# Attention, pooling and both expert sums as one block, modulation folded into the norm, and one token tile's norm among the other tile's rows

### What is the reference?

```python
h = x * (1.0 + sc1) + sh1                     # sc, sh, g: modulation, from a condition vector
y = mixer(h)                                  # layer 0: latent attention, layer 1: pooling
x = layernorm(ALPHA * x + g1 * y)
x = layernorm(ALPHA * x + g2 * peer(x * (1.0 + sc2) + sh2))
```

### Which lines change?

- B and C become one block with one list of panels and one of tiles; the semaphores go on counting, and nothing is cleared in between. The first panels of the pooling layer wait for the last row in their slots.
- Modulation is folded into gain and bias of the norm (`fold`), so that ScalarE writes the modulated value straight from the norm; ALPHA times the plain norm (`scaled`) is written into `x3` beside other work (`kept_act`).
- The norms behind `wo` and `pout` take the running sums of the first block; the gate goes into VectorE's residual (`gated_residual`).
- The query statistics go ahead of the last `zi` tile. `zi` has 6 tiles for 7 and `uq` 12 for 16: ScalarE makes the swapped halves by copies of 64 or 32 partitions. The values of the last head are multiplied among `wo`.
- Two query tiles and two key scores (`first`) come before the other two, so that selection starts from them.
- The windows are taken from the widest down, each as its tiles are there.
- Gated add, norm and output of an expert sum go by halves of 128 tokens: tile 0's among the steps of tile 1, tile 1's behind the last step. For the second sum each half is written out by a transfer of its own.

The diff, cut to its core:

```diff
+BC_PANELS = B_PANELS + C_PANELS
+C_PANELS = ([("pin", 1), ("pin", 0), ("grp", 0), ("pout", 0), ("pout", 1)]
+            + [("pq", 4), ("pk", 1), ("pq", 5), ("pq", 6), ("pq", 7)])
...
+        def half_sums_pe(e, l, a):
+            n = TT * l + a
+            for f in range(4, KD):
+                e.pe.wait_ge(sem("half_centred"), KD * n + f + 1)
+                ins = nc.tensor.matmul(M[1][:, 0:P], ones[:, :], hxc[:, f, :], start=(f == 4), stop=(f == KD - 1))
+            ins.then_inc(sem("half_shift"), 1)
+            bank = e.bank("squares", n)
+            for f in range(KD):
+                e.pe.wait_ge(sem("half_sq"), KD * n + f + 1)
+                ins = nc.tensor.matmul(bank[:, 0:P], ones[:, :], hsq[:, f, :], start=(f == 0), stop=(f == KD - 1))
+            e.filled(ins, "squares", n)
...
+            w = e.panel("pq", 4 * l)
+            for k in range(KD):
+                pe.wait_ge(sem("hp_made"), KD * l + k + 1)
+                for i in range(2):
+                    query(w, i, k)
+            keys = e.panel("pk", l)
...
+            bank = e.bank("first", l)
+            for j in range(2):
+                ins = score_part(bank, j, j, 0)
+            e.filled(ins, "first", l)
+            for i in range(2, 4):
                 for k in range(KD):
+                    query(w, i, k)
             key_scores(0)
...
+                if 140 <= s < 148:
+                    half_turn_pe(e, rd, l, 0, s - 140)
+                if s == 156:
+                    half_centre_pe(pe, rd, l, 0)
+                if s == 168:
+                    half_sums_pe(e, l, 0)
...
+                if s0 == 136:
+                    half_close_act(act, l, 0)
+                if s0 == 164:
+                    half_squares_act(act, l, 0)
+                if s0 == 174:
+                    half_shift_act(act, l, 0)
+                if s0 == 180:
+                    half_root_act(act, rd, l, 0)
+                if s0 == 188:
+                    half_out_act(act, l, 0)
...
+                if s0 == 136:
+                    half_close_dve(dve, l, 0)
+                if s0 in (152, 154):
+                    for f in range(4 * (s0 - 152) // 2, 4 * (s0 - 150) // 2):
+                        half_add_dve(dve, rd, l, 0, f)
+                if s0 == 162:
+                    rd.full("ps", 8 * l + 7)
+                    half_centre_dve(dve, rd, l, 0)
+                if s0 == 178:
+                    half_shift_dve(dve, rd, l, 0)
+                if s0 == 184:
+                    half_scale_dve(dve, l, 0)
...
+                if s == 0:
+                    pool.wait_ge(sem("norm_out"), KD * (l + 2))
...
+                    if len(B_PANELS) <= j < len(B_PANELS) + SLOTS:
+                        sp.wait_ge(sem("row_used"), max(rows_b.last[("far", 2 * (j % SLOTS) + h)] for h in range(2)) + 1)
...
+                e.feature_tiles(w, "zi", 4, 1, KD, hh, 2 * T)
                 for f in range(3):
                     pe.wait_ge(sem("lsq_made"), f + 1)
                     ins = nc.tensor.matmul(M[0][:, 0:T], ones[:, :], sq[:, f, :], start=(f == 0), stop=(f == 2))
                 ins.then_inc(sem("rms_filled"), 1)
+                e.feature_tiles(w[:, KD * P:], "zi", 5, 1, KD, hh, 2 * T)
...
+                def mixed(k):
+                    if k == MH - 2:
+                        values(MH - 1)
+                    pe.wait_ge(sem("ox_read"), k + 1)
+
+                e.several_tiles(e.panel("wo", 0), "wo", range(4), KD, oxb, T, mixed)
+                w = e.panel("wo", 1)
+                e.feature_tiles(w, "wo", 4, 1, KD, oxb, T)
+                half_sum_pe(pe, 0)
+                e.feature_tiles(w[:, KD * P:], "wo", 5, 3, KD, oxb, T)
+                last_sums_pe(pe, 0)
+                peer_pe(e, rd, rows_b, 0)
+
+                order = (4, 5, 6, 7, 2, 3, 0, 1)
+                e.several_tiles(e.panel("pin", 1), "pin", range(4, 8), KD, hp, T,
+                                lambda k: pe.wait_ge(sem("hc_made"), KD + k + 1))
...
+                act.wait_ge(sem("fold_made"), 1)
+                folded_act(act, 0, 0, hh, "h_made")
...
+                for i in range(ROT):
+                    bank = rd.full("uq", i)
+                    nc.scalar.activation(qr[:, i, :], bank[:, 0:T], ACT.Copy).then_inc(sem("qr_made"), 1)
+                    for b in range(4):
+                        ins = nc.scalar.activation(qr[(b ^ 1) * SWAP:((b ^ 1) + 1) * SWAP, ROT + i, :],
+                                                   bank[b * SWAP:(b + 1) * SWAP, 0:T], ACT.Copy)
...
+                for g in (3, 2, 1, 0):
+                    w = WINDOWS[g]
```

More of the change, by code:

```diff
@@ L176, in __init__ @@
             last[place] = s
[L177 removed]
+        self.total, self.last = uses, last
 class Ring:
@@ L1214, in peer_act @@
+            ins = nc.scalar.activation(s12[:, 0, 0:256], rd.full("first", l)[:, 0:256], ACT.Copy)
+            rd.free(ins, "first", l)
+            kept()
+            for i in range(2, 4):
                 query(i)
@@ L1413, in values @@
                 def values(h):
+                    if h == 0:
+                        for i in range(8):
+                            rd.read_wait("vm", i)
                     for a in range(TT):
@@ L1457, in _ @@
                     rd.free(nc.scalar.activation(ckv[:, i, :], bank[:, :], ACT.Copy), "zi", 3 + i)
-                for i in range(2):
-                    rd.free(nc.scalar.activation(kr[:, i, :], rd.full("zi", 5 + i)[:, :], ACT.Copy), "zi", 5 + i)
                 act.wait_ge(sem("rms_filled"), 1)
```

689 lines of the change are left out of this document (382 added, 307 removed).

### What does the profiler show before the change?

The page is one execution under the profiler, slowest core; times in us unless marked ns, Lnnn a source line. Parts: engine busy times, 40 slices in busy tenths (PEclk is TensorE's granted clock), DMA queues, the critical chain, the costliest instruction groups (busy, mean ns, idle before and its releaser), DMA issues. The chain is left out here.

```text
span 2718.2 us, 24126 instructions
## 1 busy us (share of the span) xinstructions
PE 2340.5 (86%) x8160; PEld 1493.7 (55%) x8160; DVE 1510.1 (56%) x3573; ACT 718.8 (26%) x2050; POOL 578.5 (21%) x526
## 2 busy tenths in 40 slices
PE   8999999999999989988997777777788987777776
PEld 6688888877888876475443322222674433222223
DVE  3744632283454322435777777765336777777774
ACT  2322100122210012322333333322323333332333
POOL 0000000000000000003444454452004434434531
PEclk9999999999999999999999999999899999999999
DMA  7314686441448743117999999998439999999995
GB/s 288 124 74 174 231 309 234 179 151 63 186 155 322 274 158 128 62 63 299 421 421 413 422 416 410 422 417 344 186 124 392 421 421 420 418 418 416 415 418 233
DMA packets 92171, 777.42 MB, mean 286 GB/s; under 512 B 10256, under 2 KB 11408, under 8 KB 11664
## 3 DMA queue, kind: packets, MB, share of 16 engines
q0 software_dynamic: 73728, 536.90, 47.8%
q1 hardware_dynamic: 18320, 238.99, 23.2%
HBM read 774.80 MB, written 1.05 MB: 285 GB/s over the span
## 5 line engine op out<-in xcount | busy, mean ns | idle before, releaser
L1192 PE MATMUL misc<-arena 128*128 128x512 f32 x1216 | 576.6, 609 | 155.7 <-ACT arena L1252 112.5
L1313 POOL DMA_INDIRECT arena<-tables,arena x304 | 314.7, 1035 | 1112.7 <-DVE arena L1113 971.8
L1192 PE MATMUL misc<-weight_ring,arena 128*128 128x512 f32 x832 | 389.9, 607 | 124.1 <-ACT arena L1252 114.6
L1288 DVE CUSTOM_DVE_ANT_0 arena<-arena,memT 128x1024 f32<-128x1024 f32 x304 | 372.3, 1225 | 203.0 <-DMA arena<-tables,arena 167.9
L1192 PEld LDWEIGHTS misc<-arena 128*128 128x128 f32 x1216 | 219.8, 191 | 450.6 <-issue 257.6
L278 PE MATMUL tile<-xT,weight_ring 128*128 128x256 f32 x1792 | 388.6, 379 | 0.0
L278 PEld LDWEIGHTS tile<-xT,weight_ring 128*128 128x128 f32 x1792 | 340.3, 190 | 47.9 <-issue 1.8
L1313 POOL DMA_INDIRECT weight_ring<-tables,arena x208 | 260.8, 1254 | 423.8 <-DVE arena L1113 361.2
L1288 DVE CUSTOM_DVE_ANT_0 weight_ring<-weight_ring,memT 128x1024 f32<-128x1024 f32 x208 | 254.6, 1224 | 154.2 <-DMA weight_ring<-tables,arena 120.0
L1192 PEld LDWEIGHTS misc<-weight_ring,arena 128*128 128x128 f32 x832 | 149.5, 190 | 345.1 <-ACT arena L1252 187.3
L278 PE MATMUL tile<-arena,weight_ring 128*128 128x256 f32 (+1 forms) x1136 | 274.7, 404 | 21.7 <-DVE arena L1260 11.2
(11 more groups left out here) (232 smaller groups left out, 2051.8 us busy)
## 6 DMA issues: line engine op xcount, KB each, us to landing
weight_ring<-panels SPq DMA_DIRECT2D x110, 2048.0 KB, 7.9
arena<-tables,arena POOLq DMA_INDIRECT x304
weight_ring<-tables,arena POOLq DMA_INDIRECT x208
arena<-c_rows SPq DMA_DIRECT2D x2, 1024.0 KB, 21.2
cst<-consts SPq DMA_DIRECT2D x1, 1224.0 KB, 26.8
xT<-acts SPq DMA_DIRECT2D x1, 1024.0 KB, 4.8
memT<-acts SPq DMA_DIRECT2D x1, 1024.0 KB, 11.5
arena<-acts SPq DMA_DIRECT2D x1, 1024.0 KB, 6.5
```

Of the source, the lines that this page charges most:

```text
L1192: ins = nc.tensor.matmul(M[2 * a + b][:, :], diag[:, s % NDIAG, :], slot(e.rows, s)[:, D + b * 512:D + (b + 1) * 512], start=first, stop=last)
L1288: nc.vector.tensor_tensor_reduce(out=u, in0=u, in1=ht[:, n // PH, :], scale=1.0, scalar=0.0, op0=ALU.mult, op1=ALU.add, accum_out=dot[:, c ...
L1313: pool.indirect_dma_start(slot(rows, s), None, tables, bass.IndirectOffsetOnAxis(idx[:, n % 2, k:k + 1], 0)).then_inc(landing(rows, s), 16)
```

### How long did it take before?

| | before |
|---|---|
| median of 3 runs | 2717.78 us (2716.17 to 2723.95) |
| the profiled execution | 2719.95 us, its span 2718.2 us |
| PE busy | 2340.5 us (86%) |
| DVE busy | 1510.1 us (56%) |
| ACT busy | 718.8 us (26%) |
| POOL busy | 578.5 us (21%) |
| DMA read | 774.80 MB, 285 GB/s over the span |
| gathers of POOL's queue | 73728 packets, 536.90 MB |

### What did the forecast say?

Rows were taken as bound by transfers, the dense stages and tail as a chain of engines. Gains of 35.0, 37.6 and 6.9 less 10.0 gave 69.5 us: 2719.95 to 2650.4, by the median 2648; range 2634 to 2668.

### What happened to the run time?

Change in run time: -2.7%.

The changed kernel takes 2647.2 us in the median of its first four runs (2643.02 to 2649.76), against 2718.4 for the kernel before: a ratio of 0.9734 (0.9712 to 0.9755). The forecast was 2648. Five later runs gave 2648.12 and 0.9741 (0.9727 to 0.9754); all nine together have a median of 2648.1, which the experiments are held against. The profiled execution is one of the faster ones: 2644.71 us, its span 2642.9, where before it was 2718.2.

The account below looks back on a forecast made before the run.

Parts of the forecast that it names:

- (a) to (f): First dense stage, folded norm through norm with running sums: gains of 2.8, 6.9, 3.1, 5.2, 2.4 and 6.6 us.
- (j): Second dense stage: pooling runs beside its projection instead of behind all eight tiles; gain 8.5 us.
- (k): Second dense stage, output projection to norm: 13.8 us now, 7.1 then; gain 6.7 us.
- What the rows pay: Row stages: moved norm and late indices, output transfer, last query panel and row start cost 10 us in all.
- (h): Second dense stage, last row to pooling panel: 128 tokens left and no block end; gain 14.3 us (10 to 15).
- (g): First dense stage: first selection after two query tiles, not four; 10.4 us for 18.4, gain 8.0 us.
- (i): Second dense stage: pooling projection keeps its 64 matmuls but loses some stutter at the start; gain 0.5 us.
- less is lost at the lower clock: Rival, dense stages and row starts: shorter pauses remove slow-clock losses, 12 us less, 2636 us; chance 0.08.
- the halved chain is hardly shorter: Rival, norm behind the last row: hand-offs make up the chain, 14.4 us for 9.2, twice, 2658 us; chance 0.08.
- rows give back more: Rival, row stages: eleventh gather starves transfers by 5.6 us, late indices cost 5, each twice; 2662 us; chance 0.17.
- the slower case: Rival, row stages: the moved norm's hand-offs hold VectorE ahead of the indices, 18 x 5.0 = 90 us, 2738 us; chance 0.02.

Follow-up runs that it names:

- the fastest version: The changed kernel with unread matmuls filling TensorE's pauses and the first query tile finished ahead of the second, its scores searched meanwhile; 2637.36 us, ratio 0.97.

### Why was the prediction right?

The bound was read rightly: the rows are set by their transfers from the first gather on, and the dense stages and the tail are one chain whose every microsecond counts. Three runs that lengthened the chain ahead of a gather found it so, with the row stages unmoved within 0.8 us. On the early side that has a limit: of the 1.6 us by which both gathers came earlier in the fastest version, the rows took back 1.3. GpSimd's idle time between the row stages is 101.94 us, for 103 foretold, the tail 16.64 for 16. Steps (a) to (f), (j) and (k) came out within 1.2 us each, from rows of the same kernel that already showed the form to come (the earlier trace rows for the norms) or simple counts of matmuls; (a) to (e), some 21 us, rest on the profiles alone, as no run takes them back one by one. Three kinds of term were mis-sized.

- *What the rows pay*: 10 forecast, 3.5 measured. "Row 0 would be used 28 us after the selection's start" held (1199.80 to 1228.89, 29.1), and so did the account that the eleventh gather still comes in time; the 2.0 a stage between the bounds of 0 and 5.6 (28 less 22.6 is 5.4) should have been 0. The 1.4 a stage for late indices were wrong in their mechanism: the earlier trace rows shows GpSimd waiting and the earlier trace rows a dip of the rate, but a late border was made up by the next one in the first layer, and an earlier one gained nothing. The moved norm costs 0.8 and 0.7, the half of the output about 1.85 for 1.25, each uncertain by some 0.6. That leaves nothing of the 3.5 for the 1.0 a stage of the last query panel, a term that no run tested by itself.
- *Step (h)*: 13.2 for 14.3. The first output comes after 10.4 us, not 9.2. The size of an instruction was right: 8 centrings of 128 columns take 1.66 us in the changed kernel, 0.21 each, where 0.22 was taken. The Trainium skill's 0.26 (VectorE: DVE Perf Modes, "The TRN2 errata"; an estimate) is too long for them. The halving was sized about rightly, too: 9.2 of 14.4 us is 0.64, while in the run with the whole norm at the end the form that was built takes 16.9 and 18.2 us on 256 columns, of which 10.4 are 0.62 and 0.57. What was too small is the chain that was halved. The forecast took it from the tail of before, whose norm has no second centring.
- *Steps (g) and (i)*, by the clock: "the same loss" of 1.9 us ahead of the first selection is 2.5 in the first layer (9.67 for 7.14), while the pooling projection lost nothing in the profiled execution, so that (i) gave 2.6 for 0.5. In the second profile the loss is 2.0 and (i) gives 0.9 (30.32 to 29.38): the 2.6 is partly luck of one execution. The rival "less is lost at the lower clock" came true in that one place only; elsewhere the shortened pause of 4.6 us loses about as much as the long one did. Filling the pauses shows what the rival was worth: 9.6 us, for 12.

The rival "the halved chain is hardly shorter" falls with the whole norm at the end, "rows give back more" with the run without tile 0's norm, and the slower case with both. That forecast and median lie within 1 us of each other is in part luck, as errors cancel: the rows paid 6.5 us less than forecast, but the profiled execution of before lay 1.6 above its median and that of the changed kernel 2.5 below, so that the steps of the profiles sum to 75 where the medians differ by 71.

### To carry to other kernels

Where a stage is bound by its transfers, ask what the ring covers from its first transfer on: work moved beside it was nearly free here, and even a late index was made up. Cost a chain that is to be halved from the form that will be built, not from the one that it replaces, and add to each pause of TensorE what the matmuls behind it lose at the lower clock, unless matmuls that nobody reads fill it. That loss can differ from one execution to the next by as much as a step is worth, so compare more than one profile before a step is sized by it.

### What was not expected of the hardware?

The same pause of 3.33 us was followed by matmuls at the full clock in some executions and at 0.50 in others (14.05 against 16.97 us for 32 matmuls). Cutting a block, with 108 clearings of semaphores in it, cost 4.9 us of TensorE's time; the projection behind it was 2.85 us slower at the lower clock, but so it was in a run without a cut. And a row stage kept its length (656.09 and 655.77 us) when indices came up to 5.3 us earlier, although GpSimd had been waiting for them.
